# Loads of the NSA compression in paced parts, scores of two heads in one step, the compression's first product turned round, and another order of the kernel's first steps

## What was changed

**The start:** x's pieces are loaded one by one (`first_x`), each behind some weights in SP's queue; only feed 0 stands ahead of P0, and after feeds 0 to 3 come 1, 2, 2 and 2 product tiles. Splits 0 and 1 stand ahead of the other splits and of `squares`, which comes after each feed's tiles.

**Loads:** the 2 MB of `phik_w1` become four parts of 512 KB (`cmp_load`), each waiting until a certain tile has been used (P31, P35, P39, P43); `phiv_w1`'s parts wait for P58, P59, P59 and P60 in the same way. `toeplitz(1)` waits for `cmp_weigh` 1 where it waited for `cmp_scores`, since the compression's transposed weights now lie in its buffer.

**Pairs:** `pair_scores` does the scores of two heads in one step, their six matmuls alternating between partitions 0 to 63 (bank 0) and 64 to 127 (bank 1). `in_pairs` replaces `staggered` for the 40 heads: a pair every four side steps, with the second head one or two slots behind the first. NSA's heads are taken in the order 0, 4, 1, 5, ... so that a pair lies in the two halves. `cmp_scores` takes its heads in that order too. The 128-row `scores` is left as it was.

**Compression turned:** `cmp_hidden` now takes a chunk (128 x 32, two columns of zeros) as the stationary operand and streams w1's 256 columns: 16 matmuls where there were 32, chunk c writing partitions 32(c % 4) to 32(c % 4) + 31 of bank 3. DVE copies that (128 x 256), and `cmp_fold` adds the four parts and turns the result with two matmuls against a constant 128 x 30 (`fold`). The values' compression stands behind `cmp_turn`, just ahead of `cmp_weigh`. Some buffers move.

```diff
@@ -182,6 +183,19 @@
...
+def in_pairs(items, both, stages):
+
+    slots = ((1, 2, 3, 4, 5, 6), (2, 3, 5, 6, 7, 8))
+    for slot in range(2 * len(items) + slots[1][-1] - 3):
+        for s in reversed(range(len(stages))):
+            for i, item in enumerate(items):
+                if 4 * (i // 2) + slots[i % 2][s] == slot:
+                    stages[s](item)
+        if slot % 4 == 0 and slot // 2 < len(items):
+            both(items[slot // 2])
         yield
...
@@ -348,7 +365,16 @@
...
-        self.lead_in(first, 0)
+        for g, n in enumerate((1, 2, 2, 2)):
+            self.feed(0, g)
+            if g == 0:
+                self.split_ahead(2)
+            if g < 3:
+                self.add("first_x", g=g + 1)
+            for _ in range(n):
+                next(first)
+            self.add("squares", v=0, g=g)
+        self.rstd(0)
...
@@ -493,28 +528,19 @@
...
-        yield from self.attention(range(NSA_ITEMS))
+        for slot, _ in enumerate(self.small_attention(range(NSA_ITEMS))):
+            if slot in (4, 10, 16, 22):
+                self.add("cmp_load", which=0, part=(slot - 4) // 6, begun=self.n_tile - 1)
+            yield
...
-        for which in range(2):
-            self.add("cmp_blocks", which=which)
-            for _ in range(4 if which else 1):
-                yield
-            u = self.at["cmp_hidden", which] = self.use(3)
-            self.add("cmp_hidden", which=which, u=u)
-            yield
-            self.add("cmp_gelu", which=which, u=u)
-            yield
-            self.add("cmp_rows", which=which, u=self.use(3))
-            self.at["cmp_rows"] = self.uses[3]
-            yield
-        yield
-        yield
+        yield from self.compress(0)
         self.add("cmp_keys")
-        yield
-        yield
+        for part in range(4):
+            self.add("cmp_load", which=1, part=part, begun=self.n_tile - 1)
+            yield
         u = (self.use(0), self.use(1))
         self.add("cmp_scores", u=u)
         self.at["cmp_scores"] = u
@@ -526,11 +552,27 @@
...
+        yield from self.compress(1)
         for tt in range(TT):
             u = self.at["cmp_weigh", tt] = self.use(2 + tt)
             self.add("cmp_weigh", tt=tt, u=u)
             yield
         yield from self.mixer_out(0)
+
+    def compress(self, which):
+        self.add("cmp_blocks", which=which)
+        yield
+        u = self.at["cmp_hidden", which] = self.use(3)
+        self.add("cmp_hidden", which=which, u=u)
+        yield
+        u = self.use(3)
+        self.add("cmp_fold", which=which, u=u)
+        yield
+        self.add("cmp_gelu", which=which, u=u)
+        yield
+        self.add("cmp_rows", which=which, u=self.use(3))
+        self.at["cmp_rows", which] = self.uses[3]
+        yield
...
@@ -1133,25 +1176,32 @@
...
+    def pair_scores(n, u):
+
+        qT, kT = k.view(QKT, 4, T), k.view(QKT + 1024, 4, T)
+        for b in range(2):
+            free(b, u[b])
+        at, n_at = order.at["pairs", k.item(n)[0]]
+        e.wait_ge(k.bank_read[at], n_at)
+        for i, (qb, kb) in enumerate(SCORE_BLOCKS):
+            for b in range(2):
+                m, branch, h = k.item(n + b)
+                qi, ki = (h % 4, branch) if m == 0 else (h // 2, h // 2)
+                r = slice(64 * b, 64 * b + 64)
+                t = pe.matmul(k.bank[b][:, i * P:(i + 1) * P], qT[r, qi, qb * P:(qb + 1) * P],
+                              kT[r, ki, kb * P:(kb + 1) * P], start=True, stop=True)
+                if i == 2:
+                    t.then_inc(k.bank_written[b], 1)
...
@@ -1205,18 +1255,27 @@
...
     def cmp_hidden(which, u):
-        w1, blk = k.view(R_AT, DC, T), k.view(R_AT + 4608, DC, 2, N_CMP)
-        e.wait_ge(s["cmp_landed"], 64 if which else 48)
+
+        w1, blk = k.view(R_AT, DC, T), k.view(R_AT + 4608, DC, 32)
+        e.wait_ge(s["cmp_landed"], 160 if which else 96)
         e.wait_ge(s["blocks_made"], which + 1)
         free(3, u)
+        for c in range(DC):
+            j = c % 4
+            t = pe.matmul(k.bank[3][32 * j:32 * j + 32, 0:T], blk[:, c, :], w1[:, c, :], start=(c < 4), stop=(c >= DC - 4))
+        t.then_inc(k.bank_written[3], 1)
+
+    def cmp_fold(which, u):
+
+        part = k.view(PBUF + 768, T)
+        free(3, u)
         for half in range(2):
-            for c in range(DC):
-                t = pe.matmul(k.bank[3][:, half * 30:half * 30 + 30], w1[:, c, half * P:(half + 1) * P],
-                              blk[:, c, :, :].rearrange("p g c -> p (g c)"), start=(c == 0), stop=(c == DC - 1))
+            t = pe.matmul(k.bank[3][:, half * 30:half * 30 + 30], part[:, half * P:(half + 1) * P], k.c("fold"),
+                          start=True, stop=True)
         t.then_inc(k.bank_written[3], 1)
...
@@ -2188,16 +2247,22 @@
...
+    def cmp_hidden(which, u):
+        filled(3, u)
+        dve.tensor_copy(k.view(PBUF + 768, T), k.bank[3][:, 0:T]).then_inc(k.bank_read[3], 1)
+
...
@@ -2656,7 +2721,7 @@
...
         if m == 1:
-            wait.wait_ge(k.bank_written[1], order.at["cmp_scores"][1] + 1)
+            wait.wait_ge(k.bank_written[3], order.at["cmp_weigh", 1] + 1)
...
@@ -2667,10 +2732,18 @@
...
-        wait.wait_ge(s["rstd_made"], order.at["rstd", 0])
-        pool.dma_start(k.view(R_AT, DC, T), rows_of("phik_w1")).then_inc(s["cmp_landed"], 16)
         pool.dma_start(w2[:, 0], rows_of("phik_w2")).then_inc(s["cmp_landed"], 16)
         pool.dma_start(w2[:, 1], rows_of("phiv_w2")).then_inc(s["cmp_landed"], 16)
+
+    def cmp_load(which, part, begun):
+
+        chunks = slice(4 * part, 4 * part + 4)
+        wait.wait_ge(s["tile_used"], begun)
+        wait.wait_ge(s["rstd_made"], order.at["rstd", 0])
+        if which:
+            wait.wait_ge(k.bank_written[3], order.at["cmp_hidden", 0] + 1)
+        pool.dma_start(k.view(R_AT, DC, T)[:, chunks], rows_of(("phik_w1", "phiv_w1")[which])[:, chunks]).then_inc(
+            s["cmp_landed"], 16)
...
```

More of the change, by code:

```diff
@@ L264, in product @@
                 self.n_tile += 1
-                while self.n_split < min(len(self.tiles), i + 1 + AHEAD):
-                    self.add("split", j=self.n_split)
-                    self.n_split += 1
+                self.split_ahead(i + 1 + AHEAD)
                 pair = [chunks[k0 + j] for j in range(GRAN)]
@@ L286, in product, with split_ahead @@
             yield
+    def split_ahead(self, n):
+        while self.n_split < min(len(self.tiles), n):
+            self.add("split", j=self.n_split)
+            self.n_split += 1
     def run_later(self):
@@ L403, in up, with pair_scores @@
         return self.product(f"up{j}", "A", range(DC), "evac_hidden")
+    def pair_scores(self, n):
+        for i in range(2):
+            self.at["scores", n + i] = self.use(i)
+        self.add("pair_scores", n=n, u=(self.at["scores", n], self.at["scores", n + 1]))
     def pairs(self, mixer, what, n):
@@ L428, in keep_p, with small_attention @@
         self.add("keep_p", n=n, u=self.at["turn_p", n])
+    def small_attention(self, items):
+        yield from in_pairs(items, self.pair_scores, [self.maximum, self.exponent, self.turn_p, self.keep_p, self.weigh,
+                                                      self.result])
     def weigh(self, n):
@@ L1259, in cmp_weigh @@
     def cmp_weigh(tt, u):
-        pct, vcs = k.view(R_AT + 2304, TT * HEADS, P, rows=N_CMP), k.view(PBUF + 64, 2, HD, rows=16)
+        pct, vcs = k.view(U_AT, TT * HEADS, P, rows=N_CMP), k.view(PBUF + 64, 2, HD, rows=16)
         for b in range(2):
             free(b, order.at["cmp_turn", b])
-        free(3, order.at["cmp_rows"])
+        free(3, order.at["cmp_rows", 1])
         free(2 + tt, u)
@@ L1544, in tensor_program @@
         "product": product, "first_gain": first_gain, "feed": feed, "vec_turn": vec_turn, "bias_rows": bias_rows,
-        "pairs": pairs, "scores": scores, "turn_p": turn_p, "weigh": weigh, "mixer_out": mixer_out,
-        "fox_rows": fox_rows, "fox_cols": fox_cols, "cmp_pairs": cmp_pairs, "cmp_hidden": cmp_hidden,
+        "pairs": pairs, "scores": scores, "pair_scores": pair_scores, "turn_p": turn_p, "weigh": weigh, "mixer_out": mixer_out,
+        "fox_rows": fox_rows, "fox_cols": fox_cols, "cmp_pairs": cmp_pairs, "cmp_hidden": cmp_hidden, "cmp_fold": cmp_fold,
         "cmp_rows": cmp_rows, "cmp_scores": cmp_scores, "cmp_turn": cmp_turn, "cmp_weigh": cmp_weigh, "hidden_turn": hidden_turn,
@@ L2190, in cmp_blocks @@
     def cmp_blocks(which):
-        blk, kv = k.view(R_AT + 4608, DC, 2, N_CMP), x2(which)
+        blk, kv = k.view(R_AT + 4608, DC, 32), x2(which)
+        if which == 0:
+            dve.memset(blk[:, :, 2 * N_CMP:], 0.0)
         for g in range(2):
@@ L2681, in cmp_bias @@
             s["uc_landed"], 16)
-    def cmp_hidden(which, u):
-        if which == 0:
-            wait.wait_ge(k.bank_written[3], u + 1)
-            pool.dma_start(k.view(R_AT, DC, T), rows_of("phiv_w1")).then_inc(s["cmp_landed"], 16)
     def cmp_keys():
```

(2 more changed lines are left out.)

64 lines of the change are left out of this document (28 added, 36 removed).

## What the kernel has to compute

```python
def nsa_compress(kx, pe, w1, w2):          # kx [1, 2 groups, 256, 64]
    nc = (T - 32) // 16 + 1                # 15 overlapping blocks of 32 tokens
    blk = kx[:, :, idx] + pe
    hmid = gelu(blk.reshape(B, G, nc, 32 * 64) @ w1)   # w1 2048 x 256
    return hmid @ w2                       # w2 256 x 64

def nsa_attention(q, k_cmp, v_cmp, k_slc, v_slc, k_win, v_win, gate_logits, ...):
    kc, vc = nsa_compress(k_cmp, ...phik...), nsa_compress(v_cmp, ...phiv...)
    # gates[0] * attention over kc, vc + gates[1] * over selected blocks + gates[2] * over the window

def hybrid_mixer(h, w_in, w_out, ...):
    proj = h @ w_in                        # 2048 x 5920
    o_a = nsa_attention(...)               # queries of 8 heads, keys of 2 groups
    o_b = moba_attention(...)              # s = q k / 8 + bias, causal softmax, p v
    o_c = fox_attention(...)               # bias from a running sum of log-sigmoids
    o_d = dilated_attention(...)           # three dilations, mixed
    return concat(o_a, o_b, o_c, o_d) @ w_out

x = x + rmsnorm(hybrid_mixer(rmsnorm(x, g_pre), ...), g_post)
```

## The kernel as it stood

| | |
|---|---|
| median of 3 runs | 2335.42 us (2333.27 to 2335.76) |
| the profiled execution | 2334.81 us; its span in the trace 2333.5 us |
| mean clock granted to PE | 0.972 of full |
| PE busy | 2226.4 us (95%) |
| DVE, ACT, POOL busy | 1273.8, 1109.2, 152.5 us |
| DMA | 393.51 MB, 169 GB/s over the span |
| chain that ended last | PE 87%, DVE 6%, ACT 4%, DMA 1%, issue 1% |

### Profiler output for the unedited kernel

How to read it: one execution, slowest core, us unless ns; L and a number is a source line. 1 busy time by engine, 2 the same in 40 slices (tenths; PEclk the granted TensorE clock), 3 DMA queues, 4 the chain that set the end, 5 groups by cost and what they waited for, 6 DMA issues and landing times.

```text
span 2333.5 us, 29072 instructions
## 1 busy us (share of the span) xinstructions
PE 2226.4 (95%) x11693; PEld 1892.5 (81%) x11693; DVE 1273.8 (55%) x1824; ACT 1109.2 (48%) x1780; POOL 152.5 (7%) x148
## 2 busy tenths in 40 slices
PE   7899999998999999999998999999998998998989
PEld 6689987886888888888887888879987887887877
DVE  4454345456545555555557444655556567756545
ACT  5353244455444444444445545644444555675333
POOL 1000002011000000000001000000002000000331
PEclk9998899998999999999999999999999999999999
DMA  6644354554565665665665666645655644545225
GB/s 215 210 115 130 111 145 136 172 189 136 180 198 189 190 189 188 190 190 187 191 208 172 197 195 192 199 136 155 188 176 173 211 152 132 170 138 160 65 74 198
DMA packets 202374, 393.51 MB, mean 169 GB/s; under 512 B 12657, under 2 KB 51833, under 8 KB 200832
## 3 DMA queue, kind: packets, MB, share of 16 engines
q1 hardware_dynamic: 195072, 361.72, 51.1%
q0 software_dynamic: 7168, 29.95, 3.6%
HBM read 383.15 MB, written 8.45 MB: 168 GB/s over the span
## 4 chain that ended last, share of the span: by engine, by line
PE 87%; DVE 6%; ACT 4%; issue 1%; DMA 1%; POOL 0%; SPq 0%; DVEq 0%; ACTq 0%
PE gemm L1083 26%; PE gemm L1085 25%; PE gemm L1084 25%; PE bank L1066 4%; PE bank L1153 2%; DVE w_lo L1983 1%; ACT w_hi L1580 1%; PE bank L1214 1%; DMA w_raw<-in_w_in 1%; ACT arena L1879 1%; PE bank L1457 0%; DVE spare L2413 0%; PE bank L1176 0%; PE bank L1447 0%; PE bank L1178 0%
## 5 line engine op out<-in xcount | busy, mean ns | idle before, releaser
L1983 DVE TENSOR_TENSOR w_lo<-w_raw,w_hi 128x1024 fp32r<-128x1024 f32 (+5 forms) x712 | 869.4, 1226 | 744.4 <-ACT w_hi L1580 742.7
L1580 ACT ACTIVATE w_hi<-w_raw 128x1024 fp32r<-128x1024 f32 (+5 forms) x712 | 726.0, 1025 | 665.8 <-PE gemm L1085 622.1
L1083 PE MATMUL gemm<-w_hi,xA_hi 128*128 128x512 f32 (+6 forms) x1952 | 766.3, 393 | 15.0 <-DVE w_lo L1983 15.0
L1085 PE MATMUL gemm<-w_hi,xA_lo 128*128 128x512 f32 (+6 forms) x1952 | 748.6, 383 | 0.0
L1084 PE MATMUL gemm<-w_lo,xA_hi 128*128 128x512 f32 (+6 forms) x1952 | 748.5, 383 | 0.0
L1083 PEld LDWEIGHTS gemm<-w_hi,xA_hi 128*128 128x128 f32 x1952 | 374.3, 192 | 76.7 <-DVE w_lo L1983 17.2
L1085 PEld LDWEIGHTS gemm<-w_hi,xA_lo 128*128 128x128 f32 x1952 | 373.5, 191 | 60.4
L1084 PEld LDWEIGHTS gemm<-w_lo,xA_hi 128*128 128x128 f32 x1952 | 374.4, 192 | 55.8
L1083 PE MATMUL gemm<-w_hi,xB_hi 128*128 128x512 f32 x896 | 356.2, 398 | 0.0
L1085 PE MATMUL gemm<-w_hi,xB_lo 128*128 128x512 f32 x896 | 350.7, 391 | 0.0
L1084 PE MATMUL gemm<-w_lo,xB_hi 128*128 128x512 f32 x896 | 350.3, 391 | 0.0
(11 more groups left out here) (330 smaller groups left out, 1313.3 us busy)
## 6 DMA issues: line engine op xcount, KB each, us to landing
w_raw<-in_w_up SPq DMA_DIRECT2D x128, 512.0 KB, 3.7
w_raw<-in_w_down SPq DMA_DIRECT2D x128, 512.0 KB, 3.8
w_raw<-in_ev_w_in SPq DMA_DIRECT2D x112, 512.0 KB, 3.6
w_raw<-in_w_in SPq DMA_DIRECT2D x64, 512.0 KB, 3.7
w_raw<-in_od_w_in SPq DMA_DIRECT2D x64, 458.0 KB, 3.8
w_raw<-in_w_out SPq DMA_DIRECT2D x32, 512.0 KB, 3.8
w_raw<-in_ev_w_out SPq DMA_DIRECT2D x32, 512.0 KB, 4.1
w_raw<-in_od_w_in SPq DMA_DIRECT2D x32, 512.0 KB, 4.1
```

Of the source, the lines that this page charges most:

```text
L1083: pe.matmul(out, xh, hi, start=(k0 + j == 0), stop=False)
L1085: t = pe.matmul(out, xl, hi, start=False, stop=(k0 + j == nk - 1))
L1580: act.activation(k.w_hi[:, j % SPLIT_SLOTS, 0:GRAN * w], piece, ACT.Copy).then_inc(s["w_hi_made"], 1)
L1983: dve.tensor_tensor(k.w_lo[:, slot, cols], k.raw[:, j % RAW_SLOTS, cols], k.w_hi[:, slot, cols].bitcast(F32), ALU.subtract).then_inc(s["w_ ...
```

## Forecast, written ahead of the run

PE, busy 95% of the span, was taken to bound the kernel. The terms summed to +32.9 us off the profiled 2334.8, giving 2301.9, as a median 2302.5, with a range of 2289 to 2318.5.

## Measured

The edit saved 1.4% of the run time.

The changed kernel takes 2301.73 us (median of 4 runs, 2299.42 to 2304.85; before in the same series 2334.35). The ratio is 0.9862, with a 95% interval from 0.9848 to 0.9875. The forecast was 2302.5, its range 2289 to 2318.5. The profiled execution has a span of 2300.7 where before had 2333.5, 32.8 less.

What follows compares the result with a forecast made beforehand.

Steps and rivals of the forecast that it cites:

- Start: At the kernel's start: split 0 right behind feed 0 lets P0 begin near 12.1, not 16.62; +3.5 us (2 to 4.5).
- Paced loads: PE's idle of 8.99 us near 90, and low clock behind it, go when the 2 MB load is split; +9.7 us.
- the 0.9 for the bias table: Deduction from the load gain of 10.6 us for delay by the table of biases on the same queue.
- rival (4): Loads: stall comes from weights late for another reason, or parts hold back four tiles; 3 of 9.7 gained, 2309; chance 0.05.
- Pairs: Attention heads' scores on PE: two heads for the price of one, 0.79 us a pair, 19 pairs; +15.0 us.
- the 0.07 for a longer fill: Deduction per pair of heads' scores, from 0.86 us to 0.79, for the longer fill.
- Waits at evictions: At seven evictions PE waits for ACT's eviction, then an exponent or `keep_p`; -10.4 us (-8 to -18), clock not falling.
- Rival (3): Each of the seven waits at evictions lowers PE's clock, costing 3.0 us each; 2323.5; chance 0.10.
- Compression: NSA's compression turned round: products +16.5, folds -1.1, clock +5.0, new waits -5.0, scores +1.5; +16.9 us together.
- Rival (1): Compression products: column tiles run one after another, 2 x 9.0 us instead of 4.8, 13.2 more; 2316; chance 0.12.
- The new waits: In the compression, PE waits for DVE or ACT between product, fold, gelu and rows; -5.0 us (0 to -8).
- Fox: Wait ahead of `fox_cols` goes, but PE waits some 6 us, at lower clock, before first fox head's transposes; -1.8 us.

## Review

### Why the prediction was right, point by point

- **Start:** right, with 4.0 for 3.5. Feed 0 ends at 10.27 and not at 9.78, so P0 gains 4.1 and not 4.5; but only 0.1 of that is lost by P25, where 1.0 had been taken off. No run takes this part back alone. In the traces of the ten experiments, which share this start, P25 lies between 0.4 earlier and 0.9 later than in the changed kernel.
- **Paced loads:** the term that was off by most. Forecast +9.7, measured +5.5: 3.39 of idle is left, though the prediction's sign was no wait above 1 there, and the clock behind it is no better. The mechanism was right (9.77 of idle without the pacing), the 0.9 for the bias table was not: when the table is loaded later, 3.7 come back from P25 to P33. (P141 starts 4.9 earlier; most of the rest comes at the compression's scores, where the clock fell later.) The table's 1 MB was read as a small neighbour of the 2 MB; it delays a weight tile by itself. So rival (4) was right in part, with a second reason for late weights.
- **Pairs:** +15.0 forecast. 1.72 - 0.87 = 0.85 for a pair, 17 for 20: the ratio of two was right, the 0.07 for a longer fill was not needed. The row half accounts for 0.66, shown; the other 0.2 is that two steps of PE became one, read from the rows and not tested alone. Left out of the forecast was the 0.2 that a step costs its neighbours, some 4 us for 20 steps.
- **Waits at evictions:** -10.4 forecast, 10.3 of waits measured, each at the place that the order gave, and 10 to 12 back when the order is changed. Rival (3) was right in part: behind the waits at P31 and P121 the clock fell (0.58 and 0.71 in the 4 us behind them), behind the other five not. A fall cost 4.0 x 0.42 = 1.7 and not 3.0. The prediction had named such falls as a sign that it was wrong; the two cost 3.4 us, and by luck the neighbours' 4 us, which it had not counted either, made up for them. With both, the three stretches of pairs add up: 33 steps of scores became 15, which gives 15.0 for the steps and 18 x 0.2 = 3.6 for their neighbours, less 9.3 of waits and 3.0 of clock (0.4 more lies in the slow step at P31): 6.3 against the 6.1 of the table.
- **Compression:** +16.9 forecast, +18.3 measured. The products gave 21.3 - 3.9 = 17.4 instead of 16.5: 21.26 - 14.14 = 7.1 by turning them (14.14 is two of 7.07, in one column tile; part of the 7.1 is clock, since before much of the product ran at the lower level, 0.53), 10.3 by the four column tiles. Rival (1) had put 13.2 on these, from 9.0 for a serial product that takes 7.07. The new waits are 0.66 + 1.09 + 1.07 + 1.67 = 4.5 for 5.0. The scores gave 0.7 for 1.5: they were taken to halve like the heads' scores, but alternation saves a fifth of them. The folds took 8 x 0.09 = 0.7 for 1.1. That leaves 18.3 - 17.4 + 0.7 + 4.5 - 0.7 = 5.4 for the clock and moba's two pairs (0.8), where 5.0 was forecast for the clock. No run tests the clock's part alone; the matmuls of the 24 product tiles in the stretch take 4.2 less.
- **Fox:** -1.8 forecast, -0.8 measured, by the forecast's mechanism: a gain of 8.3 up to P94, and a wait of 6.12 with low clock behind it. The wait ahead of `fox_cols` did not go, it is 1.98.
- **Sum:** the loads' 4.2 too much were made up by the start (0.5), the pairs with their waits (1.5), the compression (1.4) and fox (1.0). The total is nearer than its terms, and that is luck: no run ties an error in one to that in another.

### What to carry to other kernels

When two short steps become one on the engine that bounds, look at what frees their buffers on the in-order engine behind: here a copy ahead of an exponent took back 10 of 17 us, and moving it behind brought no new wait. Small matmuls that leave half or three quarters of the array idle are worth placing side by side, in rows or in columns, and alternating them gives more than putting them in a row. A chain that starts a later stage (here 31 us from `fox_rows`) belongs as early as its input allows, in slots whose buffers are free; and its steps want room between them (two slots less cost 7 us, in part for an open reason).
